# Stick-breaking attention: the low parts of the softplus summed on GpSimd before one pass with the matrix of ones

**Trace summary.** The page is one execution under the profiler, slowest core; times in us unless marked ns, Lnnn a source line. Parts: engine busy times, 40 slices in busy tenths (PEclk is TensorE's granted clock), DMA queues, the critical chain, the costliest instruction groups (busy, mean ns, idle before and its releaser), DMA issues.

```text
span 1290.0 us, 18065 instructions
## 1 busy us (share of the span) xinstructions
PE 1248.6 (97%) x6618; PEld 955.0 (74%) x6626; DVE 762.9 (59%) x1566; ACT 597.3 (46%) x1109; POOL 220.8 (17%) x341
## 2 busy tenths in 40 slices
PE   5999999999999999999999999999989999999998
PEld 5777666665678888888887776665657888888887
DVE  6988777887642343444557477888864424434442
ACT  4446656765752232233245365676576323223330
POOL 1472111364400000000000021125542000000000
PEclk9999999999999999999999999999999999999999
DMA  7345112202423323233332312220133333332221
GB/s 227 106 125 132 34 37 46 65 2 65 130 69 121 93 88 94 95 98 99 98 98 66 99 33 66 50 66 2 42 92 98 102 97 96 104 95 95 98 98 66
DMA packets 122584, 109.14 MB, mean 85 GB/s; under 512 B 38785, under 2 KB 105473, under 8 KB 122497
## 3 DMA queue, kind: packets, MB, share of 16 engines
q1 hardware_dynamic: 122496, 108.00, 28.2%
HBM read 100.64 MB, written 7.34 MB: 84 GB/s over the span
## 4 chain that ended last, share of the span: by engine, by line
PE 74%; DVE 12%; ACT 6%; issue 5%; POOL 1%; SPq 1%; DMA 1%; DVEq 0%; ACTq 0%; POOLq 0%
PE bank L871 20%; PE bank L873 19%; PE bank L872 19%; DVE w_lo L761 3%; PE bank L1190 2%; PE bank L1017 2%; PE bank L1233 2%; PE bank L1217 1%; PE bank L827 1%; PE bank L1041 1%; DVE score L1955 1%; PE bank L1246 1%; ACT w_hi L755 1%; PE bank L1058 1%; ACT soft L1533 1%
## 5 line engine op out<-in xcount | busy, mean ns | idle before, releaser
L871 PE MATMUL bank<-h_hi,w_hi 128*128 128x512 f32 (+1 forms) x928 | 362.1, 390 | 7.3 <-DVE w_lo L761 4.9
L873 PE MATMUL bank<-h_hi,w_lo 128*128 128x512 f32 (+1 forms) x928 | 352.2, 380 | 0.0
L872 PE MATMUL bank<-h_lo,w_hi 128*128 128x512 f32 (+1 forms) x928 | 352.1, 379 | 0.0
L761 DVE TENSOR_TENSOR w_lo<-raw,w_hi 128x2048 fp32r<-128x2048 f32 (+2 forms) x98 | 188.1, 1921 | 123.2 <-ACT w_hi L755 123.1
L871 PEld LDWEIGHTS bank<-h_hi,w_hi 128*128 128x128 f32 x928 | 175.3, 189 | 53.8 <-issue 11.1
L755 ACT CAST w_hi<-raw 128x2048 fp32r<-128x2048 f32 (+2 forms) x100 | 159.0, 1594 | 112.7 <-PE bank L873 110.1
L873 PEld LDWEIGHTS bank<-h_hi,w_lo 128*128 128x128 f32 x928 | 175.2, 189 | 33.2
L872 PEld LDWEIGHTS bank<-h_lo,w_hi 128*128 128x128 f32 x928 | 175.4, 189 | 32.1 <-issue 1.9
L1732 ACT ACTIVATE gate<-bank,gains 128x512 f32<-128x512 f32 x48 | 33.0, 688 | 166.3 <-PE bank L873 166.2
L2353 POOL TENSOR_SCALAR probs<-probs,stat 128x128 f32<-128x128 f32 (+3 forms) x128 | 75.3, 590 | 100.3 <-DVE stat L2098 99.1
L871 PE MATMUL bank<-br_hi,w_hi 128*128 128x512 f32 x192 | 74.7, 389 | 0.0
(11 more groups left out here) (250 smaller groups left out, 2141.2 us busy)
## 6 DMA issues: line engine op xcount, KB each, us to landing
raw<-in_w_in SPq DMA_DIRECT2D x56, 1024.0 KB, 5.2
raw<-in_w_branch SPq DMA_DIRECT2D x12, 1024.0 KB, 5.2
raw<-in_w_out SPq DMA_DIRECT2D x8, 1024.0 KB, 5.2
bias<-bias_dram SPq DMA_DIRECT2D x16, 256.0 KB, 3.2
bias<-bias_dram SPq DMA_DIRECT2D x16, 192.0 KB, 2.5
x_sb<-in_x SPq DMA_DIRECT2D x4, 512.0 KB, 4.6
bias_dram<-bias_out SPq DMA_DIRECT2D x8, 256.0 KB, 2.9
raw<-in_w_in SPq DMA_DIRECT2D x4, 512.0 KB, 5.0
```

Of the source, the lines that this page charges most:

```text
L761: e.tensor_tensor(w_lo[:, s % RING, a:b], raw[:, s % RAW, a:b], w_hi[:, s % RING, a:b].bitcast(F32), ALU.subtract).then_inc(*lo_signal(nam ...
L871: pe.matmul(out_ap, lh, rh, start=start and i == 0, stop=False)
L872: pe.matmul(out_ap, lh, rl, start=False, stop=False)
L873: mm = pe.matmul(out_ap, ll, rh, start=False, stop=stop and i == n - 1)
```

**Timings so far.**

| what | value |
|---|---|
| time, median of 3 runs | 1292.52 us (1292.44 to 1293.28) |
| span of the profiled execution | 1290.0 us |
| TensorE matmul busy | 1248.6 us, 97% |
| VectorE busy | 762.9 us, 59% |
| ScalarE busy | 597.3 us, 46% |
| GpSimd busy | 220.8 us, 17% |
| TensorE's share of the chain that ended last | 74% |
| granted TensorE clock, all 40 slices | 9 tenths or more |

**Task.**

```python
z = jnp.einsum('bqhd,bkhd->bhqk', qb, kf) * (dh ** -0.5)
mask = key_idx[None, :] < q_idx[:, None]
log_1m = jnp.where(mask, jax.nn.log_sigmoid(-z), 0.0)
csum = jnp.cumsum(log_1m, axis=-1)
log_a = jax.nn.log_sigmoid(z) + csum[..., -1:] - csum
a = jnp.where(mask, jnp.exp(log_a), 0.0)
return jnp.einsum('bhqk,bkhd->bqhd', a, vf)
```

**Change tried.** On GpSimd, each strip of rests is, once its own sums are taken, increased in place by the strip of the next later key tile, which already holds its own later ones; this is done for `kt` = 2 and 1. TensorE then reads one strip of rests with the matrix of ones where it read one for each later tile. The rounded parts are read as before.

```diff
--- before.py
+++ after.py
@@ -393,6 +393,7 @@
         sp_rounded = signal("sp_rounded")
         sp_split = signal("sp_split")
         stick_sum = signal("stick_sum")
+        lo_summed = signal("lo_summed")
         stick_prob = signal("stick_prob")
         prob_masked = signal("prob_masked")
         pv_done = signal("pv_done")
@@ -1037,9 +1038,13 @@
                         if kt < ST - 1:
                             pe.wait_ge(*stick_sp.at(u))
                         for k in reversed(range(kt + 1, ST)):
-                            for part in (sp_hi[:, o, SOFF[k]:SOFF[k] + S - k * P], lo_strip(o, k, S - k * P)):
-                                pe.matmul(bank[2 + u % 4][:, (k - kt) * P:w], all_later, part, start=False, stop=False,
-                                          skip_group_check=True)
+                            pe.matmul(bank[2 + u % 4][:, (k - kt) * P:w], all_later, sp_hi[:, o, SOFF[k]:SOFF[k] + S - k * P],
+                                      start=False, stop=False, skip_group_check=True)
+                        if kt < ST - 1:
+                            if kt < ST - 2:
+                                pe.wait_ge(*lo_summed.at(u - 2))
+                            pe.matmul(bank[2 + u % 4][:, P:w], all_later, lo_strip(o, kt + 1, w - P), start=False, stop=False,
+                                      skip_group_check=True)
                     for u, o, pair, kt, w in stick_units(p):
                         pe.wait_ge(*sp_split.at(u))
                         pe.matmul(bank[2 + u % 4][:, 0:w], suffix, sp_hi[:, o, SOFF[kt]:SOFF[kt] + w], start=False,
@@ -2311,6 +2316,14 @@
                         e.affine_select(out=d, in_=d, pattern=[[1, P]], compare_op=ALU.is_gt, fill=0.0, base=0,
                                         channel_multiplier=-1).then_inc(*prob_masked.tick(u))
 
+                def sum_lo(p):
+
+                    for u, o, pair, kt, w in stick_units(p):
+                        own, later = lo_strip(o, kt, w)[:, P:w], lo_strip(o, kt + 1, w - P)
+                        e.wait_ge(*stick_sum.at(u))
+                        e.tensor_tensor(own, own.bitcast(F32), later.bitcast(F32), ALU.add).then_inc(*lo_summed.tick(u))
+                        e.wait_ge(*lo_summed.at(u))
+
                 for i in range(STEPS + 1):
                     if i % ST == 1:
                         mask_probs(i - 1)
@@ -2320,6 +2333,8 @@
                             e.wait_ge(*stick_sp.at(u))
                             e.affine_select(out=d, in_=d, pattern=[[1, P]], compare_op=ALU.is_gt, fill=0.0, base=0,
                                             channel_multiplier=-1).then_inc(*sp_masked.tick(u))
+                    if i % ST in (2, 3):
+                        sum_lo(i - 1)
                     if i and i % ST != 1:
                         mask_probs(i - 1)
                     if i == 2:
```

**Predicted.** The prediction took TensorE to bound the stick-breaking stage: 5.5 us saved on its passes against 9 to 10 us paid in stalls for masks, net 4 us slower, 1296.5 us, range 1290 to 1301.

**Effect.** Run time went up by 1.5%.

The changed kernel takes 1311.63 us (median of 4 runs, 1310.89 to 1313.30) where the kernel before takes 1292.48 us (median of 4 as well): a ratio of 1.0150, 95% interval 1.0137 to 1.0163, or 19.2 us slower. The forecast was 1296.5 us with a range up to 1301 us.

The account below looks back on a forecast made before the run.

Parts of the forecast that it names:

- The saving on TensorE: Stick-breaking stage: two of eight and four of twelve narrow passes removed, 0.7 us per head pair, 5.5 us, all on the chain.
- The length of the sums: GpSimd's added sums, with waits: about 1.0 us ahead of the masks of kt = 2, 1.5 us ahead of kt = 1.
- The stalls: TensorE waiting for delayed probability masks before the product with v: about 4 us (kt = 1), 1.7 us (kt = 2), 11 us in two layers.
- What is absorbed: Gaps that exist already take up part of TensorE's 11 us of stalls, leaving 9 to 10 us paid.
- the third head pair: Its mask waits for the exponential anyway (1.64 us idle), so the sums lose next to nothing there.
- The wait for the sums themselves: TensorE's new wait for GpSimd's sums costs nothing, since they end long before its next group.

**Why the prediction was wrong in its size.**

The main cause first. The change puts two sums on GpSimd, in two of every four steps, ahead of the masks that TensorE's product with v waits for. With nothing but these two swapped, masks first and sums after, the kernel took 1289.87 us instead of 1311.63 us, 2.4 us faster than the kernel before the change, measured beside it at 1292.27 us. The direction of the forecast, its place and its kind were right: slower, through TensorE's wait for the masks. Its size was less than a quarter of what was measured (4 us against 19.2 us). Two steps failed above all: the cost of the stalls, taken as 11 us, was 19.0 us of new waiting, and what a stall does to TensorE's clock, which had no term, was 6.2 us in the profiled execution. Step by step:

- **The saving on TensorE, 5.5 us: it is 3.2 us.** With the shorter passes and no sums at all the kernel took 1289.11 us. The twelve passes of a `kt` = 0 step, which became eight, went from 1.62 to 1.17 us, as forecast, and that shows in the distance to the next product with v (0.45 to 0.48 us shorter). The saving on the eight passes of a `kt` = 1 step was counted as if on the chain, but in three of four head pairs TensorE then waits for the probabilities or their mask, and the distance between the two products with v stayed 5.83, 7.38 and 7.53 us.
- **The length of the sums, 1.0 and 1.5 us for a pair: they took 1.19 to 2.29 us and 1.87 to 2.54 us,** and the masks behind those of `kt` = 1 took 0.87 to 1.45 us, not 0.54 us. The forecast took the prices from operations beside which VectorE had none with two large inputs in SBUF. Here the sums start when the softplus masks are done, and the same masks release (through ScalarE's rounding) VectorE's subtraction of two operands, so in three of four head pairs the two engines' work meets at `kt` = 1. Both grow: VectorE's subtraction of 512 columns went from 680 to 1100 ns on average, 1208 ns in most places. In the third head pair the sums met something else of VectorE's, the splitting of a weight tile of 1,024 columns, also with two inputs in SBUF: they took 2.53 us there, and the subtraction behind them stayed at 780 ns. The Trainium skill (GPSIMD Engine Reference, Key points) says that GpSimd shares its SBUF interfaces with VectorE and contends with its instructions of two SBUF inputs; this trace agrees, with those 680 and 1100 ns. With an operation of one operand in the sums' place (647 instead of 979 ns at 256 columns) the kernel took 1298.64 us.
- **The stalls, 11 us: 19.0 us of new waiting.** In each layer the stalls before the product of `kt` = 1 were forecast at 4 us and took 7.2 us, those before that of `kt` = 2 at 1.7 us and took 2.5 us. The longer sums make the stalls longer, and the third head pair, counted as losing nothing because its mask waited 1.64 us for the exponential, lost 1.49 us, since its sums took 2.53 us.
- **What is absorbed, 1 to 2 us: it depends on which stall.** With only the sums of `kt` = 2 ahead of the masks TensorE waited 5.1 us for masks and the kernel took 1292.03 us, 2.2 us more than with all masks first. The stalls before `kt` = 1 are paid in full: the sums of `kt` = 1 make 19.6 us, from 14.3 us of waiting and the clock.
- **TensorE's clock, not in the forecast at all: 6.2 us.** In the profiled execution, behind four of the eight stalls of `kt` = 1, the granted clock fell from 1.00 to 0.50, which is 1.2 GHz, for some 3 us, and dense matmuls of 512 columns started 0.43 us apart instead of 0.23 us. Each of these stretches is 1.53 to 1.56 us longer than where the clock stayed up. With ten useless matmuls put into each of these stalls the clock stayed at 1.00, all eight stretches had their short length, and the kernel took 1307.74 us, less by 3.9 us with more work; why the medians show 3.9 us and not 6.2 us is open. That the clock is granted by how busy the engine has been is also what the Trainium skill (TensorE: Matmul & The Clock Gate, What's actually happening) says; the run with the useless matmuls agrees.

The account from the kernel without sums up to the changed one: 0.8 us for the sums out of the way, 2.2 us for those of `kt` = 2 ahead of the masks, 19.6 us for those of `kt` = 1, together 22.5 us, less the 3.2 us saved: 19.3 us, against 19.2 us measured. The 14.3 and 6.2 us inside the 19.6 us are read from the trace and come to 0.9 us too much; the profiled execution was itself 1.7 us above the median. In the traces the 0.8 us have their place in the fourth head pair, where TensorE waits longer for a mask and then for a sum. The wait for the sums themselves, forecast to cost nothing, is indeed absent in the changed kernel; with the masks first it is 0.4 us. GpSimd's half alone, with TensorE's passes as before the change, took 1314.75 us, the sum of the changed kernel and the saving, so in the medians the two halves add up.

Why the clock fell behind some stalls and not others is open: it fell behind stalls of 1.78, 1.49, 1.79 and 2.28 us, and not behind others of 1.62, 2.28, 1.62 and 1.49 us, so the length of the stall alone doesn't decide it. With GpSimd's half alone it fell behind a stall of only 0.93 us, 2 us after another of 0.83 us.

**What to carry to other kernels.**

An idle engine (GpSimd was busy for 17% here) is not a free one: what counts is which waiting result stands behind the new work in its order, so put the work that is needed late behind the work that is needed now. Price new work beside what runs at the same moment, not from a row beside which nothing of the kind ran, above all when one event releases both. And a stall of a TensorE that is otherwise full can cost more than its length, so look for the granted clock in stretches of a few microseconds; the row of 40 slices showed nothing.

**What the runs showed of the hardware that was not expected.**

- A stall of TensorE of 1.5 to 2.3 us, in a stage where it is otherwise busy, can be followed by about 3 us at a granted clock of 0.50: 1.53 to 1.56 us lost each time, four times in this kernel's trace. In the run with GpSimd's half alone a stall of 0.93 us, not long after one of 0.83 us, was followed by it too. With ten matmuls of 256 columns inside each of the eight longer stalls it happened behind none.
- GpSimd's sum of two operands and VectorE's subtraction of two operands stretch each other: 680 ns to 1100 ns for VectorE at 512 columns on average, and 1208 ns as the median of that group. The first sum of 256 columns, begun before the subtraction, took 0.70 us, and the next, begun during it, 1.06 us. An operation of one operand on GpSimd stretched the same subtraction to 829 ns only.
- The masks on GpSimd, 0.54 us for two, took 0.87 us at the one place and 1.45 us at another when they ran beside VectorE's two-operand work. It isn't only sums that are stretched, and not only here: in the kernel before, too, two masks took 1.97 us (at 226.68 us) beside such work.
